# Decode samples of a hybrid decoder step: query rows loaded to all partitions by DMA, loads in another order, additions and products moved

## The chip, the cores and the metric

The kernel runs on one core of one Trainium2 chip. The metric is device time in microseconds (us) of one launch, the median of three runs. A profile of one execution comes with it; its span is the time between the first and the last instruction that the profiler recorded.

## The reference, cut to what matters

One layer of a hybrid decoder is computed for a prompt of 1024 rows and for 8 samples of one row each. The change lies where the samples attend to their caches and where the output projection of the prompt rows runs beside that.

```python
DILATIONS = ((128, 1), (512, 4), (2048, 16))
...
def _gathered_dilated(q, k_all, v_all, span, d, n_past):
    E = q.shape[-1]
    T = q.shape[1]
    idx = n_past + jnp.arange(T)[:, None] - d * jnp.arange(span + 1)[None, :]
    valid = idx >= 0
    idc = jnp.clip(idx, 0)
    kg = k_all[:, idc]
    vg = v_all[:, idc]
    s = jnp.einsum('bthe,btjhe->bthj', q, kg, preferred_element_type=jnp.float32) * (E ** -0.5)
    pr, lse = _masked_softmax_stats(s, valid[None, :, None, :])
    return jnp.einsum('bthj,btjhe->bthe', pr, vg.astype(jnp.float32)), lse
...
        ret_new, ret_o = retention_chunk(state_ret[i].astype(jnp.float32),
                                         (q_r.astype(jnp.float32), k_r.astype(jnp.float32), v_r.astype(jnp.float32)))
        att_o = dilated_attention_sample(q_a, k_a, v_a, cache_k_win[i], cache_v_win[i])
        mix = merge_heads(ret_o, g_r, att_o, w_out[i])
```

For a sample the scores of a dilation are the products of its query row (512 numbers, 8 heads of 64) with 128 cached key rows, and there are three dilations.

## The kernel before, in words

The program is a sequence of stages. Each stage is a block in which every engine has its own list of instructions, ordered against the others by semaphores, and a stage starts when all engines have ended the one before. The stage of the change is `samples` (lines 1165 to 1452). It lies between the attention of the prompt and the stage `mixer`. SP issues the DMAs of the stage on one queue, in the order in which they are written.

**Output projection of the prompt.** `mix(t)` is the product of the 128 prompt rows of tile t with `w_out`: 48 matmuls of 128x512 into `M[t % 2]`, two PSUM banks for each parity. `mix(t, (0,))` and `mix(t, (1,))` are its two halves of 24 matmuls. Tiles 0 and 1 were done in the stage before; the samples stage does tiles 2 to 5 (`DRAIN`=2, `EARLY`=6), the next stage tiles 6 and 7. VectorE's `add(t)` (line 1318) takes `M[t % 2]` out of PSUM into the residual `HRES`. So mix(t) waits for add(t - 2), which empties its banks, and add(t) waits for mix(t).

**Scores of the samples.** For each sample b, SP loads three pieces of 128 cached key rows into `KC[:, b % 2]` (`load_k`, line 1238, 256 KB a piece; there are two slots, and the load for sample b waits until VectorE's product of sample b - 2 is done, semaphore `k_free`). VectorE multiplies the 128x1536 keys with the query row that all partitions hold (`QB[:, b]`), and sums over each head (lines 1330 and 1333). The values (`load_v`, line 1244) go into four slots of their own for samples 0 to 3. For samples 4 to 7 they go into the slots of keys and queries that are no longer needed, `KC` and `QV`, and so wait for `k_free`.

**Query rows.** Before the change, the eight query rows are loaded once (`Q8`, line 1246, 16 KB). TensorE spreads each over all partitions by a matmul with a column of the identity (line 1424, eight matmuls of 128x512 in float32), and ScalarE copies the result out of PSUM to `QB` (line 1383). These matmuls stand first on TensorE in this stage.

**Recurrent state.** `load_state` (lines 1251 to 1258) brings the samples' state and their projected rows; GpSimd updates the state and forms the outer products (lines 1289 to 1300), and signals `half_sums`.

**After the scores.** TensorE turns the scores (line 1430), VectorE and ScalarE do the softmax, TensorE turns the weights (line 1435) and multiplies them with the values (`weigh(0)` and `weigh(1)`, line 1416, four samples each). Two matmuls sum the retention rows (line 1441, semaphore `summed`), from which VectorE makes the head norm (lines 1354 to 1359). VectorE picks each head's part out of the weighed values (lines 1364 and 1366, once for each half), and a few small steps on TensorE, VectorE and ScalarE end the stage.

## Time and profile before

| what | us |
|---|---|
| median of three runs (lowest, highest) | 1443.62 (1442.38, 1444.29) |
| the profiled execution | 1443.22 |
| its span | 1441.3 |
| TensorE matmul busy in the span | 1350.0 (94%) |
| VectorE, ScalarE, GpSimd busy | 948.8, 555.9, 410.3 |
| bytes moved by DMA | 114.05 MB |

The span and 1.9 us around it make up the profiled execution's time, which lies 0.4 us under the median. Every duration below is from that one execution. Times within the stage are us from the span's start; the samples stage runs from about 528 to about 602. In a timeline row the first number is the start, the second the duration of all the instructions merged in that row, and the bracket tells how long the engine was idle before it and on what. In a row of stretches there are the busy times of the engines with the number of their instructions, then the granted share of TensorE's clock (1.00 is 2.4 GHz, 0.50 is 1.2 GHz), the mean busy share of the 16 DMA engines and the rate in GB/s.

### The profile page before, as it was taken

Reading aid. Unit: us, or ns where it says so; the run is one execution under the profiler, and the core shown is the slowest. Engines: PE = TensorE matmul, PEld = TensorE weight load, DVE = VectorE, ACT = ScalarE, POOL = GpSimd, SP = SyncE. Lnnn points to the kernel's source line nnn. Section 1 sums busy time; section 2 is a strip of 40 time slices with the busy share of each in tenths; the row PEclk is TensorE's granted clock in tenths of the full one; section 3 lists DMA queues with packets and bytes.
Section 4 is the critical chain, followed back from the end, with each engine's and each line's share of the span. In section 5 each row is a group of like instructions: output and inputs, shape, how many; then the busy total and the mean of one; then the engine's idle time right before and its main releaser. Section 6 shows DMA issues by size and latency. Waiting matters only on the chain. (4 is left out here: it accounts for less than half of the span.)

```text
span 1441.3 us, 21969 instructions
## 1 busy us (share of the span) xinstructions
PE 1350.0 (94%) x8208; PEld 670.5 (47%) x8208; DVE 948.8 (66%) x1802; ACT 555.9 (39%) x894; POOL 410.3 (28%) x416
## 2 busy tenths in 40 slices
PE   3899999989999889799999999999999999999995
PEld 2455555545555444344444444444444444444442
DVE  8666776747756757576746885168851688516767
ACT  4332332246756731042224553045520455204522
POOL 2111010134343305023423442014420144202227
PEclk9999999999999989899999999999999999999998
DMA  7111111038667768530003321022210222102103
GB/s 256 30 31 45 36 39 35 13 103 168 122 132 160 151 154 254 184 130 8 9 0 108 88 75 43 1 73 75 78 40 0 76 72 79 38 0 81 52 0 124
DMA packets 183735, 114.05 MB, mean 79 GB/s; under 512 B 83551, under 2 KB 168495, under 8 KB 183367
## 3 DMA queue, kind: packets, MB, share of 16 engines
q1 hardware_dynamic: 183631, 112.65, 29.1%
q8 instruction: 66, 1.08, 0.3%
q14 instruction: 38, 0.31, 0.1%
HBM read 83.77 MB, written 10.15 MB: 65 GB/s over the span
## 5 line engine op out<-in xcount | busy, mean ns | idle before, releaser
L1935 PE MATMUL PS<-all_MT,all_WS 128*128 128x512 f16 x1056 | 238.9, 379 | 0.9 <-ACT ffn_UC L2154 0.8
L1993 PE MATMUL PS<-ffn_WD,ffn_HG 128*128 128x512 f16 x1032 | 223.9, 379 | 0.0
L1935 PE MATMUL PS<-all_HT,all_WS 128*128 128x512 f16 x792 | 183.6, 382 | 5.9 <-PEq L1501 2.8
L1935 PEld LDWEIGHTS PS<-all_MT,all_WS 128*128 128x128 f16 x1056 | 103.2, 99 | 121.1 <-ACT ffn_UC L2142 1.5
L1993 PEld LDWEIGHTS PS<-ffn_WD,ffn_HG 128*128 128x128 f16 x1032 | 100.8, 98 | 122.4 <-issue 1.3
L522 PE MATMUL PS<-all_WS,all_HT 128*128 128x512 f16 x672 | 150.9, 379 | 2.8 <-PEq L175 1.8
L2256 DVE SCALAR_TENSOR_TENSOR ffn_C<-ffn_UC,all_CWS,ffn_C 128x511 f32<-128x511 f32 (+1 forms) x132 | 136.8, 1037 | 23.7 <-ACT ffn_C L2123 19.3
L923 PE MATMUL PS<-all_WS,all_HT 128*128 128x384 f16 x744 | 127.9, 329 | 2.9 <-PEq L476 2.9
L2212 POOL TENSOR_TENSOR ffn_HG<-ffn_C,ffn_HG 128x1032 f16<-128x1032 f32 x22 | 62.3, 2831 | 239.2 <-ACT ffn_HG L2097 239.2
L1935 PEld LDWEIGHTS PS<-all_HT,all_WS 128*128 128x128 f16 x792 | 75.8, 98 | 100.4 <-ACT ffn_UC L2158 7.0
L2328 DVE SCALAR_TENSOR_TENSOR all_HRES<-PS,all_HRES 128x1024 f32<-128x1024 f32 x24 | 29.4, 1225 | 126.0 <-PE PS L1993 125.8
L522 PEld LDWEIGHTS PS<-all_WS,all_HT 128*128 128x128 f16 x672 | 65.8, 98 | 75.5 <-issue 4.2
L923 PEld LDWEIGHTS PS<-all_WS,all_HT 128*128 128x128 f16 x744 | 70.9, 99 | 52.1 <-issue 5.0
L2203 POOL TENSOR_TENSOR ffn_F<-ffn_F 128x512 f32<-128x512 f32 x21 | 26.8, 1278 | 230.3 <-DMA ffn_F<-in_w_up 230.3
L2245 DVE SCALAR_TENSOR_TENSOR all_WS<-ffn_F,all_WS 128x1536 f16<-128x1536 f32 (+1 forms) x42 | 85.7, 2041 | 5.8 <-ACT all_WS L2086 3.8
L734 POOL TENSOR_TENSOR retention_RSTD<-retention_VE,all_EPSC 128x2 f32<-128x2 f32 x32 | 25.4, 794 | 217.6 <-DVE retention_VE L704 217.6
L2142 ACT ACTIVATE ffn_UC<-PS 128x512 f32<-128x512 f32 x22 | 12.8, 580 | 183.2 <-PE PS L1935 183.2
L85 PE MATMUL PS<-mixer_WG,all_HT 128*128 128x512 f16 x336 | 75.4, 385 | 0.0
L85 PE MATMUL PS<-all_WS,all_MT 128*128 128x512 f16 x288 | 67.3, 398 | 2.9 <-issue 2.9
L1011 ACT ACTIVATE attention_PR<-attention_PR,attention_MX 128x128 f32<-128x128 f32 (+7 forms) x64 | 49.2, 769 | 31.9 <-DVE attention_MX L1099 31.9
L882 POOL TENSOR_TENSOR attention_T<-attention_QKV,attention_ROPE 128x64 f32<-128x64 f32 (+1 forms) x72 | 26.1, 382 | 123.5 <-ACT attention_QKV L1058 76.4
L2111 ACT ACTIVATE ffn_C<-ffn_UC,all_CW,all_CWS 128x1024 f32<-128x1024 f32 x22 | 27.3, 1241 | 84.3 <-issue 80.6
(276 smaller groups left out, 2185.8 us busy)
## 6 DMA issues: line engine op xcount, KB each, us to landing
all_WS<-in_w_down SPq DMA_DIRECT2D x22, 512.0 KB, 3.3
ffn_F<-in_w_up SPq DMA_DIRECT2D x21, 512.0 KB, 4.0
ffn_F<-in_w_up SPq DMA_DIRECT2D x42, 256.0 KB, 4.7
all_STG<-in_w_in SPq DMA_DIRECT2D x24, 256.0 KB, 3.3
all_STG<-in_w_in SPq DMA_DIRECT2D x32, 192.0 KB, 3.3
samples_KC<-in_cache_k_win SPq DMA_DIRECT2D x24, 256.0 KB, 3.8
all_HRES<-in_x_prompt SPq DMA_DIRECT2D x8, 512.0 KB, 6.3
out<-attention_QKV SPq DMA_DIRECT2D x64, 64.0 KB, 1.7
```

The source lines that it names most:

```text
L85: mm = nc.tensor.matmul(out[:n], lhs(a, k), w(b, k, c), start=(k == 0 and (a, b) == (0, 0)), stop=(k == kd - 1 and (a, b) == (1, 0)))
L522: mm = nc.tensor.matmul(Z(m), HT[:, a, k, t * P:(t + 1) * P], WS[:, p % 2, b, k, :], start=(k == 0 and (a, b) == (0, 0)), stop=(k == KD - ...
L923: mm = nc.tensor.matmul(Z[:n, (g + 1) % 2, 0:384], HT[:, a, k, s * P:s * P + n], WS[:, p % 2, b, k, 0:384], start=(k == 0 and (a, b) == (0 ...
L1011: nc.scalar.activation(PR[:, x % 4, 0:w], PR[:, x % 4, 0:w], ACT.Exp, scale=-1.0, bias=MX[:, x % 4:x % 4 + 1], accum_out=SUM[:, x % 4:x % ...
L1935: mm = nc.tensor.matmul(out, UW[:, u, a, s, k], rhs(b, k), start=(start and k == ks[0] and (a, b) == (0, 0)), stop=(stop and k == ks[-1] a ...
L1993: mm = nc.tensor.matmul(db[:, half], HG[:, a, l, t * P:(t + 1) * P], WD[:, b, l, half * 512:(half + 1) * 512], start=(l == 0 and (a, b) == ...
L2111: nc.scalar.activation(C[:, 1, 0:SEQ], UC3[:, 1:3].rearrange("p s n -> p (s n)"), ACT.Identity, scale=CWS[:, 2, ch], bias=CW[:, 3, ch]).th ...
L2203: nc.gpsimd.tensor_tensor(F[:, S1], F[:, A21], F[:, A22], ALU.add).then_inc(f_chain, 1)
L2212: nc.gpsimd.tensor_tensor(HG[:, 1, c % SLOTS], C[:, 0], HG[:, 0, c % SLOTS], ALU.subtract).then_inc(lo_ready, 1)
L2245: nc.vector.scalar_tensor_tensor(UW[:, u, 1, s], F[:, s], S_W, UW[:, u, 0, s], ALU.mult, ALU.subtract).then_inc(uw_lo, 1)
L2256: return nc.vector.scalar_tensor_tensor(dst, src, CWS[:, j, x * NCH + c:x * NCH + c + 1], dst, ALU.mult, ALU.add)
L2328: nc.vector.scalar_tensor_tensor(HRES[:, t], DB[TILE_DB[t]].rearrange("p b n -> p (b n)"), UNDOWN, HRES[:, t], ALU.mult, ALU.add).then_inc ...
```

## The change

Four things change, all in the samples stage.

1. The load of `Q8`, the eight spreading matmuls and ScalarE's eight copies go. In their place SP loads each query row from DRAM to all 128 partitions: eight DMAs of 256 KB, each with a semaphore of its own, ahead of the keys of the same sample.
2. SP's order changes: the values of sample 0 are loaded ahead of the keys of sample 2, and the state ahead of the query and keys of sample 4 (it stood behind the keys of sample 4). The values of samples 1, 2 and 3 follow the keys of samples 4, 5 and 6.
3. VectorE's `add(3)` stands ahead of sample 6, the seventh, instead of sample 7; `add(2)` stays ahead of sample 4, the fifth. `add(5)` moves from ahead of the head norm to behind the last product with the gate.
4. On TensorE both halves of tile 5 stand earlier: the first ahead of the turning of the scores, the second ahead of the turning of the weights. The two matmuls of the retention rows stand ahead of `weigh(0)`.

```diff
-            Q8 = sb(st, "Q8", [P, HW])
+            q_in = sems(" ".join(f"q_in{b}" for b in range(NB)))
...
-                    sp.dma_start(Q8[:NB], scratch[4]).then_inc(q8_in, 16)
+                    def load_q(b):
+                        sp.dma_start(QB[:, b], scratch[4, b:b + 1].broadcast_to([P, HW])).then_inc(q_in[b], 16)
+
+                    load_q(0)
                     load_k(0)
+                    load_q(1)
                     load_k(1)
...
-                    for b in range(2, NB):
+                    load_q(2)
+                    load_v(0)
+                    load_k(2)
+                    load_q(3)
+                    load_k(3)
+                    load_state()
+                    for b in range(4, NB):
+                        load_q(b)
                         load_k(b)
-                        if b == 4:
-                            load_state()
-                        if b >= 4:
-                            load_v(b - 4)
+                        if b < NB - 1:
+                            load_v(b - 3)
...
-                        if b in (4, 7):
-                            add(DRAIN + (b - 4) // 3)
+                        if b in (4, 6):
+                            add(DRAIN + (b - 4) // 2)
...
-                        dve.wait_ge(qb_ready, BASE + b + 1)
+                        dve.wait_ge(q_in[b], BASE + 16)
...
-                    add(5)
                     dve.wait_ge(summed, BASE + 1)
...
+                    add(5)
                     dve.wait_ge(mhi, BASE + 4)
...
-                    for b in range(NB):
-                        act.wait_ge(q_spread, BASE + b + 1)
-                        nc.scalar.activation(QB[:, b], QPS[b % 3], ACT.Copy).then_inc(qb_ready, 1)
...
-                    pe.wait_ge(q8_in, BASE + 16)
-                    for b in range(NB):
-                        if b >= 3:
-                            pe.wait_ge(qb_ready, BASE + b - 2)
-                        nc.tensor.matmul(QPS[b % 3], IDENT[:NB, b:b + 1].broadcast_to([NB, P]), Q8[:NB], start=True,
-                                         stop=True).then_inc(q_spread, 1)
                     for t in range(DRAIN, EARLY - 1):
                         mix(t)
+                    mix(EARLY - 1, (0,))
                     pe.wait_ge(s_done, BASE + NB)
...
                     mm.then_inc(s_turned, 1)
-                    mix(EARLY - 1, (0,))
+                    mix(EARLY - 1, (1,))
                     pe.wait_ge(sr_ready, BASE + 2)
...
                     mm.then_inc(p_turned, 1)
-                    mix(EARLY - 1, (1,))
-                    weigh(0)
                     pe.wait_ge(half_sums, BASE + 1)
...
                     mm.then_inc(summed, 1)
+                    weigh(0)
                     weigh(1)
```

TensorE's list from the start of the stage. `samples_Q` is `Q8`, the 48 matmuls of a mix tile have line 85. Before:

```order
L1424 MATMUL PS<-samples_Q,all_IDENT 128x512 x8
L85 MATMUL PS<-all_WS,all_MT 128x512 x144
L1430 MATMUL PS<-all_IDENT,samples_SC 64x128 x3
L85 MATMUL PS<-all_WS,all_MT 128x512 x24
L1435 MATMUL PS<-all_IDENT,samples_SR 128x64 x3
L85 MATMUL PS<-all_WS,all_MT 128x512 x24
L1416 MATMUL PS<-samples_VC,samples_PT 8x512 x12
L1441 MATMUL PS<-samples_OUTER,all_IDENT 64x64 x2
```

and now:

```order
L85 MATMUL PS<-all_WS,all_MT 128x512 x168
L1430 MATMUL PS<-all_IDENT,samples_SC 64x128 x3
L85 MATMUL PS<-all_WS,all_MT 128x512 x24
L1435 MATMUL PS<-all_IDENT,samples_SR 128x64 x3
L1439 MATMUL PS<-samples_OUTER,all_IDENT 64x64 x2
L1421 MATMUL PS<-samples_VC,samples_PT 8x512 x12
```

The spreading matmuls are gone, 24 more matmuls of the projection stand ahead of the turning of the scores and 24 fewer between the turning of the weights and the values.

SP's queue around the state's load, `samples_KC` being keys, `samples_VC` values and `samples_SS` the state. Before, the nine pieces are the keys of samples 2, 3 and 4:

```order
L1238 DMA samples_KC<-in_cache_k_win 128x512 x9
L1255 DMA samples_GAM<-table_gsample 64x1
L1256 DMA samples_ROW<-scratch 64x7x64
L1257 DMA samples_QKH<-scratch 64x2x32
L1258 DMA samples_SS<-in_state_ret 64x2048
```

and now, from the query row of sample 2 on (`samples_QB<-scratch` is a query row):

```order
L1246 DMA samples_QB<-scratch 128x512
L1243 DMA samples_VC<-in_cache_v_win 128x512 x3
L1237 DMA samples_KC<-in_cache_k_win 128x512 x3
L1246 DMA samples_QB<-scratch 128x512
L1237 DMA samples_KC<-in_cache_k_win 128x512 x3
L1258 DMA samples_GAM<-table_gsample 64x1
L1259 DMA samples_ROW<-scratch 64x7x64
L1260 DMA samples_QKH<-scratch 64x2x32
L1261 DMA samples_SS<-in_state_ret 64x2048
```

Two query rows and the values of sample 0 are new in this stretch, and the state follows the keys of sample 3 where it followed those of sample 4; in both kernels its four DMAs come twice.

## Rows read from the trace of the kernel before

**Rows 1.** The page's first part: busy us, share of the span, instructions.
```profile
PE 1350.0 (94%) x8208; PEld 670.5 (47%) x8208; DVE 948.8 (66%) x1802; ACT 555.9 (39%) x894; POOL 410.3 (28%) x416
```

**Rows 2.** Timeline of TensorE in the samples stage: start, duration, engine, line.
```profile
530.00 13.83 PE L1424 MATMUL PS<-samples_Q,all_IDENT 8*128 8x512 f32 x16 [2.40 <-DMA samples_Q<-scratch]
543.77 32.98 PE L85 MATMUL PS<-all_WS,all_MT 128*128 128x512 f16 x144
578.63 0.52 PE L1430 MATMUL PS<-all_IDENT,samples_SC 128*64 128x128 f32 x3 [1.89 <-DVE samples_SC L1333]
578.99 5.34 PE L85 MATMUL PS<-all_WS,all_MT 128*128 128x512 f16 x24
...
589.88 2.76 PE L1416 MATMUL PS<-samples_VC,samples_PT 128*8 128x512 f32 x24
592.57 0.45 PE L1441 MATMUL PS<-samples_OUTER,all_IDENT 128*64 128x64 f32 x4
...
595.11 0.60 PE L1416 MATMUL PS<-samples_QB,samples_PT 128*8 128x512 f32 x2
```

**Rows 3.** Timeline of VectorE in the samples stage.
```profile
528.74 2.35 DVE L1318 SCALAR_TENSOR_TENSOR all_HRES<-all_HRES,PS 128x1024 f32<-128x1024 f32 x2 [5.07 <-PEq L810]
...
533.78 1.76 DVE L1330 TENSOR_TENSOR samples_PRD<-samples_KC,samples_QB 128x1536 f32<-128x1536 f32 x1 [2.11 <-DMA samples_KC<-in_cache_k_win]
...
556.06 1.22 DVE L1318 SCALAR_TENSOR_TENSOR all_HRES<-all_HRES,PS 128x1024 f32<-128x1024 f32 x1 [7.69 <-PE PS L85]
...
562.43 4.08 DVE L1330 TENSOR_TENSOR samples_PRD<-samples_KC,samples_QB 128x1536 f32<-128x1536 f32 x1
...
574.43 2.35 DVE L1330 TENSOR_TENSOR samples_PRD<-samples_KC,samples_QB 128x1536 f32<-128x1536 f32 x1
576.82 1.75 DVE L1333 TENSOR_REDUCE samples_SC<-samples_PRD 128x24 f32<-128x1536 f32 x1
...
584.70 0.36 DVE L1348 COPY samples_PT<-PS 128x192 f32<-128x192 f32 x1 [1.71 <-PE PS L1435]
...
594.71 0.28 DVE L1359 TENSOR_TENSOR samples_MIX<-samples_RO,samples_ROW 64x128 f32<-64x128 f32 x1
...
597.40 1.01 DVE L1366 TENSOR_REDUCE samples_AO<-samples_OUTER 128x64 f32<-128x512 f32 x1
```

**Rows 4.** Stretches of 4 us: busy times, then TensorE's clock, DMA share, GB/s.
```profile
536.00:540.00 4.00, 4.00 (x6) 1.61 (x5) 3.83 (x3) 1.19 (x2) 0.00 (x0) 0.50 0.58 197
540.00:544.00 4.00, 4.00 (x6) 1.12 (x5) 3.83 (x3) 1.32 (x3) 0.00 (x0) 0.50 0.71 201
544.00:548.00 4.00, 4.00 (x12) 1.50 (x11) 3.83 (x3) 0.47 (x1) 0.00 (x0) 0.59 0.99 246
...
556.00:560.00 4.00, 4.00 (x21) 1.80 (x19) 3.94 (x2) 0.78 (x1) 3.92 (x2) 1.00 1.04 378
...
576.00:580.00 4.00, 2.11 (x12) 0.96 (x11) 3.86 (x6) 0.00 (x0) 2.15 (x3) 1.00 0.56 125
```

**Rows 5.** The state's load (line 1258): its issues, and the time to landing.
```profile
L1258 SPq DMA_DIRECT2D samples_SS<-in_state_ret x2: 604/608/612, 546.2 to 548.8; - x2
...
DMA to landing us min/median/max: 5.2/5.6/5.9
```

**Rows 6.** Stretches of 1 us at the start of the queue and in the next stage.
```profile
529.00:530.00 1.00, 0.00 (x0) 0.00 (x0) 1.00 (x2) 0.00 (x0) 0.00 (x0) 1.00 0.43 59
...
607.00:608.00 1.00, 1.00 (x4) 0.45 (x3) 0.73 (x1) 0.52 (x2) 0.00 (x0) 0.50 1.06 246
...
610.00:611.00 1.00, 1.00 (x6) 0.49 (x5) 1.00 (x3) 0.00 (x0) 0.02 (x1) 1.00 1.09 412
```

**Rows 7.** TensorE's restart after a pause in a later stage: timeline row and stretch.
```profile
759.02 4.37 PE L1935 MATMUL PS<-all_HT,all_WS 128*128 128x512 f16 x12 [2.82 <-PEq L1501]
...
759.00:760.00 1.00, 0.98 (x3) 0.42 (x4) 0.00 (x0) 0.00 (x0) 0.00 (x0) 0.50 0.00 0
...
762.00:763.00 1.00, 1.00 (x5) 0.40 (x4) 0.00 (x0) 0.00 (x0) 0.00 (x0) 0.83 0.94 368
```

More of the change, by code:

```diff
@@ L1199, in build @@
              pv_done, var_ready, rstd_ready, ret_done, att_done, state_out, ms_turned, mhi, new_ready,
-             half_sums, summed, bank_zero, pool_c, mixed, r_ready, aged, ao_ready, chosen, q8_in, q_spread, qb_ready) = sems(
+             half_sums, summed, bank_zero, pool_c, mixed, r_ready, aged, ao_ready, chosen) = sems(
                 "tab_in row_in ss_in k_free v_free s_done s_turned sr_ready chain exp_done p_turned pt_ready "
                     "pv_done var_ready rstd_ready ret_done att_done state_out ms_turned mhi new_ready "
-                    "half_sums summed bank_zero pool_c mixed r_ready aged ao_ready chosen q8_in q_spread qb_ready")
+                    "half_sums summed bank_zero pool_c mixed r_ready aged ao_ready chosen")
             k_in = sems("k_in0 k_in1")
+            q_in = sems(" ".join(f"q_in{b}" for b in range(NB)))
             v_in = sems(" ".join(f"v_in{b}" for b in range(NB)))
@@ L1222, in build @@
             RPS = PS[:R8, 7, 0:E]
-            QPS = (PS[:, 4], PS[:, 5], PS[:, 7])
             APS = PS[:R8, 7, P:P + E]
```

## The prediction

> **What bounds the kernel now.** TensorE multiplies in 94% of the span [rows 1], so at first sight 13.8 us less of it [rows 2] should come off the time. Whether it does is read from the stage itself, where the reader should look at who waits. TensorE spreads the queries from 530.0 for 13.83 us, then does tiles 2 to 4 without a break in 32.98 us, to 576.75 [rows 2]. Then it waits 1.89 us for VectorE's last sum over sample 7, which ends at 576.82 + 1.75 = 578.6 [rows 2, 3]. So the scores end the first part of the stage, and TensorE only nearly does. VectorE in its turn lost 7.69 us ahead of add(2), which waited for the product of tile 2 [rows 3]; that product is late because the spreading stands ahead of it. The second part hangs on TensorE: half a tile in 5.34 us, the turning of the weights, the other half for as long, the values from 589.88 on, and at last VectorE's sums, which end at 597.40 + 1.01 = 598.4 [rows 2, 3]. I call the end of the last score T. Before, T is 578.6, and the last sum comes 19.8 us behind it. All engines meet at the end of the stage, so what the stage gains or loses there goes into the time unchanged.
>
> **The first part: T.** TensorE now starts tile 2 as soon as add(0) is done, about 530 (two additions take 2.35 us from 528.74 [rows 3]), and needs six halves of 5.34, 32.0 us, to 562. Add(2) finds its product done, so VectorE's wait of 7.69 us is gone. By the engines alone T would come far earlier. What is late next is the DMA queue, which now carries eight query rows to 128 partitions (256 KB each, 2.1 MB together, where 16 KB went before) and more values ahead of the late keys. I add up what must land before sample 7 can be multiplied.
>
> - A group of three pieces (keys or values of a sample, 786 KB): between 536 and 540 the queue moved exactly one, with the engines busy 0.58 of 4 us, 2.3 us; between 540 and 544 one more at 0.71, 2.8 us [rows 4]. With much queued, 378 GB/s were reached, which is 2.1 us [rows 4]. I take 2.5. Eight groups of keys and four of values (samples 0 to 3 stand ahead): 30.0.
> - A query row: no load of this kind from this table is in the trace. The nearest is the next stage's load of a vector to all partitions: while two of those ran, the rate was 246 GB/s, and 412 soon after [rows 6], a factor of 1.67. A third of a key group is 0.7 to 0.95. As plain bytes it is then 0.7, at 246 GB/s 1.1, and if the extra belongs to each of the 128 pieces and not to the byte (524 KB need 2.1 us and not 1.3, so 0.86 more), 1.6. I take 1.1, which is nearest to the measured rate: 8.8.
> - The state: engines full from 544 on [rows 4]; its last piece is issued at 548.8 and lands 5.9 later, at 554.7 [rows 5]. Less about 2.5 for the keys of sample 4 ahead of it and some landing time, 7.5.
> - Two small tables: 0.4.
>
> Together 46.7 us from 529.6, where the queue's data begin [rows 6], to 576.3. Then the last sample: product 2.35, sum 1.75 [rows 3], T = 580.4, which is **1.8 us later** than before. VectorE's own work fits below that: four samples at 1.76 + 1.75 and four at up to 4.08 + 1.75 (the product is slower while GpSimd works on the state [rows 3]), with two additions of 1.2, are about 40 us from 533.8.
>
> By the Trainium skill (DMA: Bandwidth & Descriptors, section Bandwidth), a load of 1 MB to 128 partitions moves at 341 GB/s. The row of 540 to 544 is below that, at 283 GB/s per full share; by the page's rate the groups are 27.7 and the queries 6.2, and T comes at 575.5. That is close to the first rival below, whose price comes from rows.
>
> **The second part.** The first half of tile 5 (5.34) now runs ahead of T and comes off the path, if it is done by then. It waits for add(3), which stands behind sample 5; that leaves the two samples 6 and 7, at least 2 x (2.35 + 1.75) plus waits, for a half that takes 5.34 at full clock. TensorE pauses ahead of it, from 562 to about 570 by the same sum (keys up to sample 5, 34 us, then 4.08 + 1.75 + 1.2), so it starts at the low clock of 1.2 GHz: at a restart after a pause of 2.82 us the clock stood at 0.50 and came back after 3.3 us, with 0.83 in the fourth [rows 7], which loses half of these, 1.7. The half takes 7.0, ends near 577.5, and TensorE waits some 3 us for T. Behind T: the two retention matmuls (0.45) move ahead of the values, so the head norm, which ended at 594.99 and held up the first sum of the values (weigh(0) had ended at 592.64), runs beside weigh(0). Then only one pair of sums is left behind TensorE's end, about 1.7, where it was 598.4 - 595.7 = 2.7: 1.0 off. Against that TensorE has no second half to cover VectorE's copy of the weights (0.36) behind the turning: 0.4 on. Sum: -5.3 - 1.0 + 0.4 = **-5.9 us**. Values of samples 5 to 7 are still loaded behind the last product; they are wanted at about T + 9.3, and before they were due at T + 14.4 (592.57 + 0.45): with nine pieces of 0.83 issued from T - 1.7 on, they land near T + 7.5, a margin of 2 us. Add(5), 1.2 us, now stands between the last gate product and the last step of the stage, beside TensorE's turning and ScalarE's copies: nothing, and 1.2 at the most. ScalarE's eight copies and the spreading cost nothing by their going, since VectorE's or the queue's waits cover them. Five semaphores more: nothing that a row could show.
>
> **Sum.** +1.8 - 5.9 = -4.1. Against the profiled execution's 1443.2 (0.4 under the median) this gives **1439.1 us**. A difference within 0.2%, 2.9 us, is about what a measurement of this kernel can tell from no change: 1440.7 to 1446.5.
>
> **The rivals.**
> *The queue keeps up.* At the 378 GB/s of a full queue, queries at 0.7: five of these 3.5, six groups 12.6, the state 7.5 and the tables 0.4 put sample 4's keys at 553.6; then VectorE sets T with four samples of 3.2 (between 2.35 and 4.08) + 1.8 and one addition, 574.8. -3.8 - 5.9: 1433.5. For it speaks that SP now issues far ahead, so the queue is deep; against it that this rate stands in one stretch only, without new issues beside it.
> *The clock is low at T.* If TensorE's pause ahead of T lets the clock fall, the second half of tile 5 loses 1.7 as above: 1440.8, no change. A pause of 1.89 us left the clock at 1.00 through 576 to 580 [rows 2, 4]; one of 2.82 us did not [rows 7], and here 3 us are expected, so this is open. The Trainium skill (TensorE: Matmul & The Clock Gate, on HAM oscillation) has it that waits between bursts of matmuls throw the engine back to half rate; by that rule the low clock applies. The trace agrees for the longer pause.
> *The queue is slower than its mean.* Groups at 2.8, queries at 1.6 (128 reads of the same 2 KB): 33.6 + 12.8 + 7.9 = 54.3 us, T = 588.0, +9.4 - 5.9: 1446.7, **slower** than before. It decides from a queue of 53.7 us on, which brings T to 587.4. For it speaks the drop to 246 GB/s; against, that most stretches are better than 2.8.
> *Between these* lies a queue some 2 to 5 us longer than I take: 1441 to 1444.
> That the spreading's 13.8 us come off whole, as TensorE's 94% suggests, I exclude: the queue's bytes do not allow a T so early.
>
> **How the numbers follow.** Forecast with its neighbours 0.40, queue keeps up 0.16, low clock 0.18, longer queue 0.14, slower 0.12. Of the low clock a small part ends below 1440.7. So faster 0.57, same 0.31, slower 0.12. The range goes from 1433.0 to 1444.5; it leaves out the slow queue and a little on either side.
>
> **What would show it.** Right: VectorE's waits ahead of samples 2 and 4 name DMA, the wait ahead of add(2) is gone; T lies at 578 to 583; the half ahead of the scores' turning ends before T; the last sum follows T by about 14 us. Wrong: T below 576, or above 587, query rows that take 1.6 us or more each; or over 16 us from T to the last sum, with the clock at 0.50 behind T.

## The result and the profile after

The changed kernel takes **1434.12 us** (median of 5 runs, 1428.84 to 1436.73) where the kernel before, run beside it, takes 1443.62 (5 runs, 1442.38 to 1445.90): a ratio of 0.9939 [0.9916, 0.9962]: faster by 0.6%, and the whole interval lies below 1. The forecast was 1439.1 in a range of 1433.0 to 1444.5. The profiled execution of the changed kernel is the slowest of its five, 1436.73, with a span of 1434.6.

The page's first part stands as in [rows 1]: TensorE's busy time is 7.9 us lower, its share is the same.

```profile
PE 1342.1 (94%) x8192; PEld 667.6 (47%) x8192; DVE 948.3 (66%) x1802; ACT 551.4 (38%) x886; POOL 411.1 (29%) x416
```

The stage itself is compared from SP's first DMA in it to SP's first DMA of the next. Timeline of SP, kernel before:

```profile
528.40 0.30 SPq L1246 DMA_DIRECT2D samples_Q<-scratch  x1
...
602.40 0.81 SPq L1514 DMA_DIRECT2D mixer_STG<-in_w_ple_gate  x2
```

and the changed kernel, with the issues around the state between:

```profile
531.07 0.34 SPq L1246 DMA_DIRECT2D samples_QB<-scratch  x1
...
544.22 1.28 SPq L1237 DMA_DIRECT2D samples_KC<-in_cache_k_win  x3
...
552.15 1.38 SPq L1237 DMA_DIRECT2D samples_KC<-in_cache_k_win  x3
...
596.60 0.81 SPq L1513 DMA_DIRECT2D mixer_STG<-in_w_ple_gate  x2
```

The stage lasts 65.5 us where it lasted 74.0: **8.5 less**. The span is only 6.7 less, because the stages ahead of it, which the change does not touch, ended 2.7 later in this execution; what follows took 0.9 less. The medians lie 9.5 us apart; the 1.0 above the stage's 8.5 is no more than single runs differ by. Over all profiles below the stage begins anywhere between 525.4 and 531.1, so stages, and not spans, are compared from here on. From the stage's start to T, the end of the last score sum, it is now 48.2 us (50.2 before), and from T to the last sum over weighed values 13.7 (19.8).

Timeline of VectorE, changed kernel (compare [rows 3]):

```profile
538.74 1.76 DVE L1338 TENSOR_TENSOR samples_PRD<-samples_KC,samples_QB 128x1536 f32<-128x1536 f32 x1 [4.36 <-DMA samples_KC<-in_cache_k_win]
...
546.39 1.76 DVE L1338 TENSOR_TENSOR samples_PRD<-samples_KC,samples_QB 128x1536 f32<-128x1536 f32 x1 [0.42 <-DMA samples_KC<-in_cache_k_win]
...
553.53 1.21 DVE L1326 SCALAR_TENSOR_TENSOR all_HRES<-all_HRES,PS 128x1024 f32<-128x1024 f32 x1
559.54 3.03 DVE L1338 TENSOR_TENSOR samples_PRD<-samples_KC,samples_QB 128x1536 f32<-128x1536 f32 x1 [4.80 <-DMA samples_KC<-in_cache_k_win]
...
575.57 1.90 DVE L1338 TENSOR_TENSOR samples_PRD<-samples_KC,samples_QB 128x1536 f32<-128x1536 f32 x1
577.51 1.75 DVE L1341 TENSOR_REDUCE samples_SC<-samples_PRD 128x24 f32<-128x1536 f32 x1
...
591.99 1.01 DVE L1373 TENSOR_REDUCE samples_AO<-samples_OUTER 128x64 f32<-128x512 f32 x1
```

The 7.69 us ahead of add(2) are gone (553.53 has no bracket). VectorE now waits for DMA ahead of samples 0, 2 and 4, and from sample 4 on for nothing: 19.7 us of its own work lead to T at 579.26.

Timeline of TensorE, changed kernel (compare [rows 2]):

```profile
532.72 32.94 PE L85 MATMUL PS<-all_WS,all_MT 128*128 128x512 f16 x144 [2.51 <-DVE all_HRES L1326]
571.53 6.97 PE L85 MATMUL PS<-all_WS,all_MT 128*128 128x512 f16 x24 [5.87 <-DVE all_HRES L1326]
579.32 0.52 PE L1430 MATMUL PS<-all_IDENT,samples_SC 128*64 128x128 f32 x3 [0.82 <-DVE samples_SC L1341]
579.67 5.34 PE L85 MATMUL PS<-all_WS,all_MT 128*128 128x512 f16 x24
...
585.27 0.45 PE L1439 MATMUL PS<-samples_OUTER,all_IDENT 128*64 128x64 f32 x4
585.79 2.76 PE L1421 MATMUL PS<-samples_VC,samples_PT 128*8 128x512 f32 x24
```

The first half of tile 5 runs slowly (6.97 for 5.34) in front of T, ends 0.8 us before it, and costs nothing there. The second half is at full speed.

Stretches of the changed kernel (the last columns are TensorE's clock, DMA share, GB/s; compare [rows 4]):

```profile
536.00:548.00 12.00, 12.00 (x54) 5.26 (x53) 8.63 (x5) 0.00 (x0) 0.00 (x0) 0.95 1.01 346
548.00:556.00 8.00, 8.00 (x39) 3.62 (x37) 6.54 (x5) 0.00 (x0) 0.00 (x0) 1.00 0.99 211
556.00:572.00 16.00, 10.13 (x47) 4.38 (x46) 12.24 (x6) 2.00 (x1) 14.80 (x4) 0.88 1.04 368
```

From 536 to 572 the DMA engines are nearly always full. Keys, values and query rows move at 346 to 368 GB/s; only the stretch of the state's load is slow, 211. In the packets of the trace the state's 128 pieces of 8 KB took 4.6 us of 16 engines, and the 1152 pieces of 128 and 256 bytes of the rows that come with it 1.5.

### The profile page after: what moved, and what is told of

Same layout as the page of the kernel before. It is cut to its first block and busy times, and to the rows that moved or that the text cites. A ratio compares the mean times of both kernels' runs of the same rounds, so it can differ in the third digit from the quotient of the medians.

```text
span 1434.6 us, 21946 instructions
## 1 busy us (share of the span) xinstructions
PE 1342.1 (94%) x8192; PEld 667.6 (47%) x8192; DVE 948.3 (66%) x1802; ACT 551.4 (38%) x886; POOL 411.1 (29%) x416
```

## The experiments

All start from the changed kernel unless said otherwise. Times in us, from one profile each; the ratio is that of the times to the kernel before. The intervals of e3, e4, e6, e9 and e10 overlap that of the changed kernel, so what is said of their parts rests on the stage of one profile each; the two profiles of the changed kernel (changed, e10) agree within 0.2 us in each column.

| run | start to T | T to last sum | stage | ratio [95%] |
|---|---|---|---|---|
| before | 50.2 | 19.8 | 74.0 | 1 |
| changed | 48.2 | 13.7 | 65.5 | 0.9939 [0.9916, 0.9962] |
| e1 old order of products | 47.3 | 22.8 | 73.9 | 1.0006 [0.9991, 1.0022] |
| e5 only the new order of products | 50.2 | 16.8 | 70.6 | 0.9974 [0.9959, 0.9989] |
| e2 spreading back | 48.6 | 16.7 | 69.0 | 0.9975 [0.9963, 0.9987] |
| e3 one query row | 47.9 | 13.7 | 65.3 | 0.9946 [0.9926, 0.9967] |
| e4 state behind sample 4 | 49.8 | 13.7 | 67.1 | 0.9950 [0.9932, 0.9968] |
| e6 add(3) early | 48.3 | 15.6 | 67.5 | 0.9948 [0.9928, 0.9969] |
| e7 state on ScalarE's queue | 55.3 | 13.9 | 73.0 | 0.9995 [0.9978, 1.0012] |
| e8 the same, tile 5 whole | 55.0 | 17.7 | 76.3 | 1.0012 [0.9995, 1.0028] |
| e9 mixed order | 49.1 | 15.2 | 67.9 | 0.9954 [0.9937, 0.9970] |
| e10 the changed kernel again | 48.0 | 13.8 | 65.6 | 0.9946 [0.9926, 0.9966] |
| e11 state in one load, by halves | 66.0 | 14.1 | 83.7 | 1.0082 [1.0062, 1.0102] |
| e12 state in one load, in pairs | 46.1 | 13.7 | 63.4 | 0.9922 [0.9892, 0.9951] |

### The parts of the change apart: e1, e5, e2

**e1** puts TensorE's products and add(5) back to their old places and keeps the rest:

```diff
+                    add(5)
                     dve.wait_ge(summed, BASE + 1)
...
-                    add(5)
                     dve.wait_ge(mhi, BASE + 4)
...
-                    mix(EARLY - 1, (0,))
                     pe.wait_ge(s_done, BASE + NB)
...
-                    mix(EARLY - 1, (1,))
+                    mix(EARLY - 1, (0,))
                     pe.wait_ge(sr_ready, BASE + 2)
...
+                    mix(EARLY - 1, (1,))
+                    weigh(0)
                     pe.wait_ge(half_sums, BASE + 1)
...
-                    weigh(0)
                     weigh(1)
```

> The changed kernel with TensorE's order behind the fourth tile and the place of add(5) as before; query loads, load order and add(3) as changed. Measured in the stage, from SP's first DMA of the samples stage (S) to the end of the last score sum (T), from T to the end of the last sum over the weighed values, and to the first DMA of the next stage; before 50.2, 19.8 and 4.0 (74.0 together), changed 48.2, 13.7 and 3.6 (65.5). Theory (the reordered products give back 6 us behind T, the rest of the change 2 us ahead of it): T stays at 48.2, TensorE idles from about 33 to T and starts again at the low clock, so 19.8 + 1.7 behind T, about 73.5 in all, the time of before within 2 us. Rival (the 13.8 us of spreading that TensorE no longer does are the gain): the stage stays under 68 us and the time at 1434 to 1437.

Nothing is gained, though T comes 2.9 us sooner than before. Timeline of TensorE, e1, and a stretch behind T:

```profile
574.25 0.85 PE L1429 MATMUL PS<-all_IDENT,samples_SC 128*64 128x128 f32 x3 [12.74 <-DVE samples_SC L1341]
574.88 7.98 PE L85 MATMUL PS<-all_WS,all_MT 128*128 128x512 f16 x24
...
574.00:578.00 4.00, 3.75 (x11) 1.69 (x12) 3.13 (x8) 0.66 (x2) 1.10 (x3) 0.50 0.90 254
```

With the spreading gone TensorE has nothing to do ahead of T for 12.74 us, its clock falls to 0.50, and the half tile behind T takes 7.98 us instead of 5.34. What T gains is lost there.

**e5** is the kernel before with only the order of products and add(5) changed; spreading, loads and additions stay.

```diff
+                    mix(EARLY - 1, (0,))
                     pe.wait_ge(s_done, BASE + NB)
...
-                    mix(EARLY - 1, (0,))
+                    mix(EARLY - 1, (1,))
                     pe.wait_ge(sr_ready, BASE + 2)
...
-                    mix(EARLY - 1, (1,))
-                    weigh(0)
                     pe.wait_ge(half_sums, BASE + 1)
...
+                    weigh(0)
                     weigh(1)
```

> The kernel before with only the order behind the fourth tile changed: both halves of tile 5 one place earlier, the retention matmuls ahead of the values, add(5) at the end. Spreading, loads and add(3) as before. Theory (the reordered products are worth 6 us, but while TensorE still spreads the queries its list reaches the turning of the scores only 3 to 4 us behind T): T at 50 after S, the last sum 16.7 to 17.5 behind it, the stage 69 to 71 us where it was 74.0, the time 3 to 5 us under before. Rival (the order gains only together with the query loads): the stage at 73 or more, the time within 2 us of before.

**e2** is the changed kernel with the spreading back in place of the eight loads:

```diff
-                        sp.dma_start(QB[:, b], scratch[4, b:b + 1].broadcast_to([P, HW])).then_inc(q_in[b], 16)
+                    sp.dma_start(Q8[:NB], scratch[4]).then_inc(q8_in, 16)
...
+                        nc.tensor.matmul(QPS[b % 3], IDENT[:NB, b:b + 1].broadcast_to([NB, P]), Q8[:NB], start=True,
+                                         stop=True).then_inc(q_spread, 1)
```

> The changed kernel with the query rows spread by TensorE and copied by ScalarE as before (Q8 loaded once, no query loads); load order, add(3) and the order of the products as changed. Theory: TensorE has 13.8 + 33.0 + 5.3 us to do ahead of the turning of the scores, so the turning stands at 53.8 after S although T comes at about 50 (add(2) waits for tile 2 again); 13.7 and 3.6 behind it: about 71 in all, 2 to 4 us faster than before. Rival A (the query loads are what gains everything): as before, 74. Rival B (the order of loads and products gains everything, the query loads nothing): 65.5, the time of the changed kernel.

Both gain part. Timeline of TensorE, e5 and then e2:

```profile
528.48 14.02 PE L1424 MATMUL PS<-samples_Q,all_IDENT 8*128 8x512 f32 x16 [2.39 <-DMA samples_Q<-scratch]
542.43 37.97 PE L85 MATMUL PS<-all_WS,all_MT 128*128 128x512 f16 x168
580.23 0.49 PE L1431 MATMUL PS<-all_IDENT,samples_SC 128*64 128x128 f32 x3
```

```profile
527.02 11.23 PE L1426 MATMUL PS<-samples_Q,all_IDENT 8*128 8x512 f32 x16 [2.38 <-DMA samples_Q<-scratch]
538.18 39.06 PE L85 MATMUL PS<-all_WS,all_MT 128*128 128x512 f16 x168
577.08 0.49 PE L1433 MATMUL PS<-all_IDENT,samples_SC 128*64 128x128 f32 x3
```

T is at 577.13 in e5, but TensorE is not through with its list until 580.23: 3 us of the half tile are still behind T. In e2 it is the same: T at 574.00, the turning at 577.08. So the order of products alone is worth 3.4 us of the stage, the rest alone 0.1, both together 8.5. **The spreading's going pays by making room for the half tile ahead of T**, and not by an earlier T. That e2 is 1.6 us shorter than e5 does not price the order of the loads: the spreading ran 11.23 us in one and 14.02 in the other, at the same work, because in e2 the clock stayed at full for nearly 3 us of it (0.97 in 528 to 530) and in e5 for almost none (0.63 in the same stretch, which it entered at 528.48).

### What sets T: e3, e4, e7

**e3** leaves out the query rows of samples 1 to 7: their scores use sample 0's query row.

```diff
-                        load_q(b)
...
-                        dve.wait_ge(q_in[b], BASE + 16)
+                        dve.wait_ge(q_in[0], BASE + 16)
```

> The changed kernel without seven of its eight query loads: all samples use the query row of sample 0, so the scores of samples 1 to 7 are other numbers. Theory (in a full queue a query row costs its bytes, 0.7 us, and only those ahead of the keys of sample 4 are on the path): the wait ahead of sample 4 falls from 4.8 to about 2, T from 48.2 to about 45.2, the stage to 62.5. By the price of the forecast, 1.1 each, T would fall by 4.4 or more, to 43.8, the wait ahead of sample 4 to nothing. Rival (VectorE alone sets T): T stays within 0.5 us of 48.2.

T moved by 0.3 us, not 3. Timeline of VectorE, e3, sample 4:

```profile
557.07 3.94 DVE L1334 TENSOR_TENSOR samples_PRD<-samples_KC,samples_QB 128x1536 f32<-128x1536 f32 x1 [4.88 <-DMA samples_KC<-in_cache_k_win]
```

The wait ahead of sample 4 is as long as in the changed kernel, but what comes before it is shorter: sample 4 starts 27.2 us behind the stage's start, 0.8 sooner than in e10 and 1.3 sooner than in the first profile. That is about the one query row behind the state. The three ahead of it pass while the queue waits for slots of keys anyway: the state's first DMA is issued 13.4 us behind the stage's start, and 13.5 in e10 (14.5 in the first profile). Most of the 0.8 is then lost, since sample 4's product beside GpSimd takes 3.94 where it took 3.03 and 3.30. So seven loads of 256 KB to 128 partitions are nearly free for T here. What else stands ahead of sample 4's keys in the queue is the state; the next two runs move that.

**e4** puts the state behind the keys of sample 4, where it was before the change:

```diff
-                    load_state()
                     for b in range(4, NB):
                         load_q(b)
                         load_k(b)
+                        if b == 4:
+                            load_state()
```

> The changed kernel with the state's eight loads behind the query and keys of sample 4, where they stood before. Theory (queue and VectorE meet at the keys of sample 5): sample 4 starts some 4 us earlier, but the keys of sample 5 land when they did, so the wait moves to sample 5 and T stays within 1 us of 48.2; GpSimd starts 3 us later. Rival (the wait of 4.8 us ahead of sample 4 is lost time): T falls by 3 to 4 us, the stage to about 62.

Timeline of VectorE, e4, samples 4 and 5:

```profile
549.68 1.75 DVE L1339 TENSOR_TENSOR samples_PRD<-samples_KC,samples_QB 128x1536 f32<-128x1536 f32 x1
...
560.14 5.66 DVE L1339 TENSOR_TENSOR samples_PRD<-samples_KC,samples_QB 128x1536 f32<-128x1536 f32 x1 [6.93 <-DMA samples_KC<-in_cache_k_win]
```

The wait only moves from sample 4 to sample 5, which starts 33.4 us behind the stage's start as in the changed kernel, and its product takes 5.66 beside GpSimd, where the changed kernel's took 4.05 (1.76 alone). T is 1.6 later.

**e7** lets ScalarE issue the state's loads at the start of the stage.

```diff
-                    load_state()
...
+                    for half in range(2):
...
+                        nc.scalar.dma_start(SS[r], state_ret.rearrange("a b h d e -> (a b h) d e")[:, d]).then_inc(ss_in, 16)
```

> The changed kernel with the state's eight loads issued by ScalarE at the start of the stage, where it has nothing else to do, and not by SP ahead of the keys of sample 4. Theory (the keys of sample 4 wait for the state, and the state for the slot of sample 3's keys; the queries and the queue's bytes do not set T): the wait of 4.8 us ahead of sample 4 goes, T comes at 44 to 45 after S where it was 48.2, the stage at 61 to 62, the time 3 to 4 us under the changed kernel. Rival (the sum of all bytes sets T, as in the forecast): the keys of samples 0 to 3 come as much later as those of sample 4 come earlier, T stays at 47.5 to 49.

T comes 7 us later instead of 3 to 4 sooner, and also 6 later than the rival had it: neither was right. Timeline of VectorE, e7, samples 0, 1 and 2:

```profile
538.70 1.76 DVE L1328 TENSOR_TENSOR samples_PRD<-samples_KC,samples_QB 128x1536 f32<-128x1536 f32 x1 [6.24 <-DMA samples_KC<-in_cache_k_win]
...
545.12 1.76 DVE L1328 TENSOR_TENSOR samples_PRD<-samples_KC,samples_QB 128x1536 f32<-128x1536 f32 x1 [2.88 <-DMA samples_KC<-in_cache_k_win]
...
553.21 5.57 DVE L1328 TENSOR_TENSOR samples_PRD<-samples_KC,samples_QB 128x1536 f32<-128x1536 f32 x1 [4.54 <-DMA samples_KC<-in_cache_k_win]
```

Two issuing engines share the same 16 DMA engines: the state's 8-KB pieces run from 535 to 547, between the keys of the first samples, and nothing covers that. Ahead of samples 0 to 2 alone VectorE waits 13.7 us, where all its waits for keys in the changed kernel are 9.6.

### TensorE's clock: e6, e8

**e6** moves add(3) directly behind add(2); **e8** is e7 with that and with tile 5 whole ahead of the turning of the scores.

```diff
-                        if b in (4, 6):
-                            add(DRAIN + (b - 4) // 2)
+                        if b == 4:
+                            add(DRAIN)
+                            add(DRAIN + 1)
```

and, in e8 alone:

```diff
-                    mix(EARLY - 1, (0,))
+                    mix(EARLY - 1)
                     pe.wait_ge(s_done, BASE + NB)
...
-                    mix(EARLY - 1, (1,))
                     pe.wait_ge(sr_ready, BASE + 2)
```

> The changed kernel with add(3) right behind add(2), ahead of sample 4, in the wait for its keys. Theory (the clock at T decides): add(3) is hidden, T falls by 1.2 to about 47; the first half of tile 5 follows tile 4 without a pause and ends near 40 after S, so TensorE idles some 7 us ahead of T and starts its second half at the low clock: 16.4 and not 13.7 from T to the last sum, the stage about 67 where it was 65.5. Rival (the pause does not matter): the stage at 64.3.

> As the kernel with the state's loads on ScalarE, and add(3) right behind add(2), and both halves of tile 5 ahead of the turning of the scores. Theory: tile 5 ends at about 45.5 after S, one or two us behind T; TensorE then has nothing to do during the softmax (4.5 us), the weights are turned some 5 us behind the scores, the last sum stands about 14 behind T, the stage at 60.5 to 61.5. If the clock falls in that pause the values take up to twice as long, and the stage is at 63 or more. Rival: as in the run with the state's loads alone, no gain from the two other moves.

Timeline of TensorE, e6, and a stretch behind T:

```profile
574.21 0.84 PE L1431 MATMUL PS<-all_IDENT,samples_SC 128*64 128x128 f32 x3 [9.69 <-DVE samples_SC L1342]
574.86 6.92 PE L85 MATMUL PS<-all_WS,all_MT 128*128 128x512 f16 x24
...
574.00:578.00 4.00, 3.79 (x11) 1.68 (x12) 3.10 (x8) 0.69 (x2) 1.07 (x3) 0.50 0.86 256
```

and e8, with a stretch behind the turning of the weights:

```profile
591.84 0.39 PE L1432 MATMUL PS<-all_IDENT,samples_SR 64*128 64x64 f32 x3 [2.78 <-DVE samples_SR L1345]
...
592.68 4.46 PE L1419 MATMUL PS<-samples_VC,samples_PT 128*8 128x512 f32 x24
...
594.00:595.00 1.00, 1.00 (x12) 0.29 (x8) 0.53 (x2) 0.00 (x0) 0.40 (x1) 0.50 0.16 57
```

In both the granted clock falls to half, in the pause (e6) or soon behind it (e8), and what comes next pays: 1.6 us for a half tile, 1.7 for the values. That is not all of e8's loss: its stage is 3.3 us longer than e7's. Tiles 4 and 5 could start only at 566.49, behind the two additions, which stand behind the late keys, so the scores are turned 4.7 us behind T; tile 5 did not end 1 to 2 us behind T, as the theory had it. T did not move in e6, so an earlier add(3) is worth nothing. In the changed kernel add(3) is late enough that the half tile fills the time up to T and the clock is back at full for what follows.

### Mixing, and once more: e9, e10

**e9** has add(3) early, tile 5 whole ahead of the turning, one half of the state on each side of the keys of sample 4, and the values one sample later. **e10** is the changed kernel unchanged.

```diff
-                    load_state()
+                    load_state((0,))
...
+                        if b == 4:
+                            load_state((1,))
+                        if b > 4:
+                            load_v(b - 4)
...
```

> The changed kernel with four moves of order: add(3) directly behind add(2) ahead of sample 4, both halves of tile 5 ahead of the turning of the scores, the state's eight DMAs in two groups of four (one ahead of the query and keys of sample 4, one behind them), and the values of samples 1 to 3 one sample later. Theory: the state's slow pieces hold the queue as long in all, but sample 4 waits only for half of them, so VectorE's waits ahead of samples 4 and 5 together fall from 4.8 us to about 3 and T comes 1 to 2 us sooner; behind T tile 5 is gone altogether, but TensorE is idle ahead of the turning and its clock falls in the softmax, so the values take 4.5 instead of 2.76 and the last sum follows T by 13 to 17 us. Together within 3 us of the changed kernel: ratio to the kernel before 0.992 to 0.996. Rival: the split state delays sample 5 as much as it helps sample 4, T stays, and the low clock makes it 3 us slower than the changed kernel: ratio 0.996 to 0.998.

> The changed kernel once more, unchanged, beside the mixed order on the same chip. The theory (stage 8 to 9 us shorter, rest of the program unchanged) expects a ratio of 0.993 to 0.996 and T 48 us, the last sum 13.7 us behind T; if the 8 us between its runs came from the waits on DMA ahead of samples 0 and 4, T moves by some us from one profiled execution to the next. Rival: a longer T here by over 3 us would mean that the queue's rate in the first profile was luck.

Timeline of VectorE, e9, samples 4 and 5:

```profile
556.84 1.76 DVE L1341 TENSOR_TENSOR samples_PRD<-samples_KC,samples_QB 128x1536 f32<-128x1536 f32 x1 [3.54 <-DMA samples_KC<-in_cache_k_win]
...
562.40 3.31 DVE L1341 TENSOR_TENSOR samples_PRD<-samples_KC,samples_QB 128x1536 f32<-128x1536 f32 x1 [2.02 <-DMA samples_KC<-in_cache_k_win]
```

The two waits are 5.6 together and not 3, and T is no sooner; the values, at the low clock, take 4.76 for 2.76. e10 repeats the changed kernel's stage within 0.1 us; its time is 1432.91 (1431.00 to 1437.59).

### The state's load: e11, e12

In the changed kernel the 128 pieces of 8 KB took 580 ns each in the mean, 4.6 us of 16 engines. **e11** makes one load to all 128 partitions of the two loads to 64, the halves as an outer dimension:

```diff
-                            sp.dma_start(SS[r], state_ret.rearrange("a b h d e -> (a b h) d e")[:, d]).then_inc(ss_in, 16)
+                        sp.dma_start(SS[:].rearrange("p d e -> p (d e)"),
+                                     state_ret.rearrange("a b h (f d) e -> f (a b h) (d e)", f=2)).then_inc(ss_in, 16)
```

> The changed kernel, with the two loads of 512 KB of the state, each to 64 partitions in 8-KB pieces, put into one of 1 MB to all 128 partitions; the same pieces, the same place in the queue, the three small loads of each half unchanged. In the changed kernel's trace the 128 pieces of 8 KB took 580 ns each, 4.6 us of 16 engines, and the stretch moved some 210 GB/s, where the 2-KB pieces of keys took 87 to 90 ns, 23 bytes per ns against 14. Theory: the pieces are slow because a load to 64 partitions reaches half of the ways into SBUF; with 128 partitions at the keys' rate the 1 MB takes 2.8 us, so the keys of sample 4 land 1.8 us sooner, and one issue of 0.6 us goes too: VectorE's wait ahead of sample 4 falls from 4.8 to about 2.8, T to 46 us behind the stage's start, and the stage to 63.5 (ratio to the kernel before 0.991 to 0.995). Rival: pieces of 8 KB are slow in themselves, or the place they are read from is: they stay near 580 ns each, and T, wait and ratio are the changed kernel's (48, 4.8, 0.9946).

A clear miss: T comes 18 us later. Timeline of VectorE, e11, sample 4, and stretches:

```profile
576.20 3.31 DVE L1339 TENSOR_TENSOR samples_PRD<-samples_KC,samples_QB 128x1536 f32<-128x1536 f32 x1 [23.07 <-DMA samples_KC<-in_cache_k_win]
```

```profile
552.00:556.00 4.00, 4.00 (x20) 1.80 (x19) 1.13 (x2) 0.00 (x0) 0.00 (x0) 1.00 0.47 136
556.00:560.00 4.00, 4.00 (x20) 1.84 (x19) 0.00 (x0) 0.00 (x0) 0.00 (x0) 1.00 0.39 143
```

The DMA engines are half idle while everything waits. In the trace's packets two of the state's pieces are in flight at a time for 21.6 of 24 us: only two of the 16 engines carry this load, and the keys of sample 4 are there only behind its end at 572.7; meanwhile all loads together move 136 to 143 GB/s. A single piece, though, took 311 ns in the median, where it was 605 (364 and 580 in the mean). The Trainium skill (DMA: Bandwidth & Descriptors, section "Why a DMA increments its semaphore by 16 and not by 1") says that a load runs on the largest number of engines, up to 16, that divides the slowest dimension of both its sides; that is 2 on the side of DRAM here, and the trace agrees, with two pieces in flight.

**e12** therefore changes the layout: half f of state r lies on partition 2r + f, so the slowest dimension is 128.

```diff
-                            sp.dma_start(SS[r], state_ret.rearrange("a b h d e -> (a b h) d e")[:, d]).then_inc(ss_in, 16)
+                        sp.dma_start(SS[:].rearrange("p d e -> p (d e)"),
+                                     state_ret.rearrange("a b h (f d) e -> (a b h f) (d e)", f=2)).then_inc(ss_in, 16)
...
-                        mm = nc.tensor.matmul(RPS, IDENT[:, half * R8:(half + 1) * R8], OUTER[:, 0], start=(half == 0), stop=(half == 1))
+                        mm = nc.tensor.matmul(RPS, IDENT[:, half::2], OUTER[:, 0], start=(half == 0), stop=(half == 1))
```

> The changed kernel with the state in another layout: the two halves of a head's state lie on neighbouring partitions (2r and 2r+1) instead of r and 64+r, so that the state is one load of 1 MB whose slowest dimension is the 128 partitions, not a dimension of 2 as in the run before, where only two pieces were in flight. Its small loads are four instead of six (decay, the rows once on 64 partitions, the values row twice, the two projected rows), 0.24 MB in all less; the two matmuls that sum the halves take every second column of the identity, and the store is one of 1 MB. Theory: 64 partitions were what made the pieces slow (580 ns in the changed kernel, 311 ns as the median with two in flight): on all 16 engines and all partitions they take some 350 ns, 2.8 us in place of 4.6; with 0.6 us of small pieces and three issues of 0.6 us less, sample 4 starts about 3 us sooner than the changed kernel's 28 to 28.5 us behind the stage's start, T comes at 45 to 46 in place of 48, the stage is 62.5 to 64 long in place of 65.6, and the ratio is 0.991 to 0.994. Rival: pieces of 8 KB are slow when 16 engines take them at once, wherever they go: 550 ns or more each, T at 47 or later, ratio 0.9946. Second rival: VectorE is hindered earlier by GpSimd, which starts sooner too, and T gains less than sample 4 does.

Timeline of VectorE, e12, samples 4 to 7:

```profile
556.78 1.78 DVE L1339 TENSOR_TENSOR samples_PRD<-samples_KC,samples_QB 128x1536 f32<-128x1536 f32 x1 [3.50 <-DMA samples_KC<-in_cache_k_win]
...
562.30 2.26 DVE L1339 TENSOR_TENSOR samples_PRD<-samples_KC,samples_QB 128x1536 f32<-128x1536 f32 x1 [1.95 <-DMA samples_KC<-in_cache_k_win]
...
567.77 1.88 DVE L1339 TENSOR_TENSOR samples_PRD<-samples_KC,samples_QB 128x1536 f32<-128x1536 f32 x1 [0.30 <-DMA samples_KC<-in_cache_k_win]
...
572.45 2.36 DVE L1339 TENSOR_TENSOR samples_PRD<-samples_KC,samples_QB 128x1536 f32<-128x1536 f32 x1 [1.02 <-DMA samples_KC<-in_cache_k_win]
```

The pieces take 356 ns in the mean (579 in e10), near the theory's 350; sample 4 starts 26.3 us behind the stage's start (28.5 and 28.0 in the two profiles of the changed kernel). T is 2 us sooner and the stage 63.4, as expected. The time is 1430.41 (1428.53 to 1434.88). The intervals of e12 and of the changed kernel overlap, so the times alone do not separate the two; the stage, in one profile 2.1 us shorter than in both of the changed kernel, speaks for a gain. The gain at sample 4 is 1.7 to 2.2, less than the 3 expected, and the waits ahead of samples 5 to 7 say why no more comes of it: the queue is the bound again. The Trainium skill (SBUF — State Buffer, section "Door 1: The DMA port swizzle") has it that a load to 64 partitions reaches half of the ways into the buffer; the trace agrees, with 580 ns a piece on 64 partitions and 356 on 128. That the partitions are the cause is not shown by this alone: e12 also reads the state from DRAM in one run instead of every other 8 KB, and has 320 small pieces fewer (0.4 us of 16 engines). And the two stores of the state, from the same 64 partitions each, are not slow: in the changed kernel their 8-KB pieces took 309 ns in the median, with about 16 in flight.

## Why the prediction was right, and where it was not

The verdict and the range held, but the forecast lay 5 us above the time, and 3.8 of them lie in the first part of its sum.

- **The first part, forecast +1.8, measured -2.0.** The step that failed is the queue's sum, with 2.5 for a group and 1.1 for a query row. From its first data at about 532.5 the queue was done near 573.1, 40.6 us and not 46.7. The first row and group took 4.0; the state took 6.0, not 7.5; the other seven query rows and eleven groups took 30.6 us for 10.5 MB, 343 GB/s: 2.3 a group and 0.8 a query row. The price of 1.1 came from a row of another stage, 246 GB/s [rows 6], and did not carry over: the stretch from 556 to 572 moved 368 GB/s with at least three query rows in it, and e3, with seven rows less, moves T by 0.3. The Trainium skill (DMA: Bandwidth & Descriptors, section Bandwidth) gives 341 GB/s for a single load of 1 MB issued by GpSimd; the 343 measured here agree. By the prediction's estimate with that figure T lay 45.9 us behind the first data, where 46.8 were measured.
- **What sets T.** The forecast had the last keys set it. They were there in time; the first rival, "the queue keeps up", named what happened: the keys of sample 4 come late, and VectorE's own work does the rest. The prediction let VectorE's work run through from 533.8 and so found it shorter than the queue; it did not count it from sample 4 on. By its own prices that path, with sample 4's keys at 558.0 and 21.2 us behind them, ends at 579.2, only 1.2 ahead of the queue's 580.4, so a little less for the queue was enough to change what sets T. The rival put T at 45.2 us from the queue's first data, the forecast at 50.8; measured were 46.8. Its time, 1433.5, is within 0.7 of the median, but not part by part: sample 4 started 27.0 us behind the first data and not 24.0, and VectorE then needed 19.7 and not 21.2.
- **The sign that held by luck.** T was to lie at 578 to 583, and it lies at 579.26; but the whole stage began 2.7 us later in this execution. It comes 48.2 us behind the stage's start, which in the profile of the kernel before would be 576.6, under that band.
- **The second part, forecast -5.9, measured -6.1.** Each piece is there: half a tile off the path, the retention matmuls ahead of the values, one pair of sums behind TensorE's end, where [rows 3] had two. Another 0.4 came behind the last sum; add(5) shows no cost there.
- **The clock.** The half at the low clock was put at 7.0 and took 6.97. How near that is, is luck: in e10, the same kernel, it took 7.68. The pause ahead of T was put at 3 us and was 0.82 (none in e10), so the second rival's condition did not arise. e6 made it arise and gave a price of 1.6 for the 1.7 forecast, e1 behind a longer pause 2.6.
- **What the sum hid.** The two parts were added as if apart. e1 and e5 show that they are not: 0.1 and 3.4 alone, 8.5 together. The forecast had it implicitly, in "if it is done by then".
- That the spreading's 13.8 us would not come off whole was right: 8.5 did.

Not settled: why single runs of the same kernel lie up to 8 us apart. Part of it is ahead of the stage, whose start moves by 5.6 us from profile to profile.

## What to carry to other kernels

Taking work off the busiest engine paid here only because something from behind the next meeting point could move into the gap; without that, in e1, the gap cost clock as well. When a sample waits for DMA, look at what stands ahead of it in the queue and at its rate: the slow stretch, not the largest sum of bytes, was the wait. e11 and e12 speak for giving a load all 128 partitions and a slowest dimension that all engines can share.

## What the runs showed of the hardware

- Query rows loaded to 128 partitions show no surcharge: a stretch with at least three of them moved 368 GB/s, and its 2-KB pieces took 90 ns in the mean, as in e3 without them.
- A load of 1 MB whose slowest dimension was 2 had two pieces in flight and took 24 us; the keys behind it came after it (e11).
- Loads issued by a second engine delayed the first engine's keys by more than they saved: T came 7 us later (e7).
- A pause of 2.51 us ahead of tile 2 left the clock alone in some executions and not in others: the 144 matmuls of tiles 2 to 4 took 32.94 us in the changed kernel, e1, e4 and e11, and 31.27 in e3, behind the same pause.
- A product of VectorE that takes 1.76 us alone took up to 5.76 beside GpSimd (e8).
